# The even layer's token-major products with 512 moving weight columns, ahead of alternating queries and keys

## The chip, the cores and the metric

One Trainium2 chip, 8 cores, each running the same program on its own inputs: cores 0 to 3 on the long sequence (512 tokens), cores 4 to 7 on the short one (256 tokens, laid down twice to fill 512). No core sends anything to another. The metric is the device time of one execution in microseconds, taken on the slowest of the 8 cores; lower is better. The median of several runs is what is compared.

## The reference, cut to what matters

A two-layer encoder in float32, 1024 features, run once on each sequence. The change lies in layer 0, the even layer:

```python
def even_mixer(h, w_in, ..., w_out, lam_init):
    z = h @ w_in                                   # 1024 -> 3104 columns
    aq, ak, av, bq, bk, bv, bg, blr = split_cols(z, EVEN_IN_SIZES)
    ...
    a_out = diff_attention(aq.reshape(B, T, 4, 2, 64), ak.reshape(B, T, 4, 2, 64),
                           av.reshape(B, T, 4, 128), lam, sub_g, lam_init)
    ...                                            # lg_f, lg_b: logsigmoid(low-rank gates) / 16
    o = gla_direction(q, k, v, lg_f) + flip_t(gla_direction(flip_t(q), flip_t(k), flip_t(v), flip_t(lg_b)))
    b_out = rmsnorm(o, gla_norm_g) * silu(bg)      # gated linear attention in chunks of 64
    mix = concatenate([a_out, b_out])
    return mix @ w_out
```

`av`, `bv` and `bg` are 512 columns each, `aq` and `ak` also; `bq` and `bk` 256 each, the low-rank gate 32. A modulation vector `silu(c) @ w_mod + b_mod` scales and shifts every norm. After the mixer come a residual, a norm and a gated feed-forward layer, then layer 1.

## The kernel before, in words

Every product is made in three TensorE passes (high part by high part, high by low, low by high), so each weight tile is first loaded raw by SP's DMA queue, its high part is then rounded off by ScalarE (`split_piece`, line 1623) and the low part is the difference on VectorE (line 2106). A weight tile is a "unit"; `plan_units` (line 95) gives the units their order and their places in a ring of 8 slots of 4 KB per partition. A slot's next load (`load`, line 757) waits in SP's queue until the last unit that read the slot has been multiplied, and so does its split: ScalarE and VectorE split at fixed points of their own programs (`split_to(u.i - 2)` ahead of a unit, `split_to(u.i - 1)` half-way in a token-major unit), and there they wait for the data to land with all that they have queued behind.

Units of kind "feature" are 128 weight columns, held still while 512 tokens move (line 1093): 24 matmuls of 512 columns. Units of kind "token" are 256 weight columns that move against a tile of 128 tokens held still (line 1055): 4 tiles of 24 matmuls of 256 columns, and the result is token-major. The even layer's order is `bqk0` (4 feature units), `lowrank0`, `bv0` (2 token units), `aq0` (4), `ak0` (4), `bg0` (2 token), `av0` (2 token), then the output product `outb0` (8 units of half depth) and `outa0` (8).

The rest of the layer is cut into steps, written as generators (`mix_even`) that run in step on TensorE, ScalarE and VectorE: 14 gate steps (for each of 4 combinations: logits at line 1240, absolute value, exponential and logarithm on ScalarE at 1823 to 1825, a scan on VectorE, three more exponentials, a turn at line 1246), 14 state steps (line 1277 on TensorE, 2451 and 2454 on VectorE), 17 value steps (1290, 1302, 1308), 7 turning steps (1234), and 26 attention steps: 22 rounds and 4 turns. A round scores one tile of one head (1341), turns the weights of two rounds before (1350) and applies those of three rounds before (1361); after a head's four tiles a square root on ScalarE (1785) and its scaling follow. `place` (line 549) says after which slot of which unit a step stands; a slot is half of a feature unit or half of a token tile. TensorE runs its program in order, so a step that has to wait holds the product behind it.

Beside this 16 "half" steps (`half_steps`, lines 1016 and 2165) bring in the rest of the modulation: GpSimd's DMA queue loads 768 KB for each into one of two buffers (`half_raw`), TensorE multiplies it (line 1025), and after eight of them VectorE copies the sum (`half_rows`, line 2170) and TensorE turns it (line 1031). Before the even layer ends, GpSimd's queue also brings `x` back from memory (line 907), once the last value step is through.

Of the kernel before, what the change touches and what calls it, by code (L numbers as in the profile page):

```python
# [94 lines left out]
def plan_units():  # L95
# [4 lines left out]
    slots_of_kind = {"token": 2, "feature": 1, "narrow": 0, "wide": 4, "rows": 2}  # L100
# [14 lines left out]
    for name, count, kind, ks in (("bqk0", 4, "feature", KD), ("lowrank0", 1, "narrow", KD), ("bv0", 2, "token", KD),  # L115
                                  ("aq0", 4, "feature", KD), ("ak0", 4, "feature", KD), ("bg0", 2, "token", KD),
                                  ("av0", 2, "token", KD), ("outb0", KD, "feature", KD // 2), ("outa0", KD, "feature", KD // 2)):
        add(name, range(count), kind, ks)
# [23 lines left out]
def build(nc, w, y_out):  # L142
# [7 lines left out]
    with ctx:  # L150
# [55 lines left out]
        half_raw = [at(f"half_raw{b}", Z + (9 + 6 * b) * KB, [P, MOD_HALF]) for b in range(2)]  # L206
        half_rows = at("half_rows", Z + 21 * KB, [P, HALF_COLS])
# [161 lines left out]
        groups_of = {"feature": 1, "narrow": 1, "token": TILES, "wide": 1, "rows": 1}  # L369
# [12 lines left out]
        for u in units:  # L382
# [9 lines left out]
            if u.kind in ("token", "wide"):  # L392
# [12 lines left out]
            for m in range(groups_of[u.kind]):  # L405
                keys = (u.banks[m],) if u.kind in ("token", "wide") else (2 * u.pair, 2 * u.pair + 1)
# [95 lines left out]
        def slots_of(u):  # L502

            return {"token": 2 * TILES, "wide": 4}.get(u.kind, 2)
# [6 lines left out]
            ("bqk0", 2, (0, 1)), ("bqk0", 3, (0, 1)), ("lowrank0", 0, (0, 1)), ("bv0", 0, (1, 3, 5, 7)), ("bv0", 1, (1, 3, 5, 7)),  # L511
            ("aq0", 0, (0, 1)), ("aq0", 1, (1,)), ("aq0", 2, (0,))) for slot in slots]
# [224 lines left out]
        def _(sp):  # L737
# [75 lines left out]
            columns("aq0", src, 0)  # L813
            columns("ak0", src, 512)
# [166 lines left out]
        def _(pe):  # L981
# [216 lines left out]

            def wide_unit(u, stationary, mix=None, before=None):
# [37 lines left out]
            def mix_even():  # L1237
# [30 lines left out]
                for by, count in phase["bv0"][1].free[-1:]:  # L1268
                    pe.wait_ge(free[by], count)
# [64 lines left out]
                def a_scores(it):  # L1334
# [3 lines left out]
                    pe.wait_ge(mix_lo, turns[0])  # L1338
                    for c in range(2):
# [13 lines left out]
                def a_values(it):  # L1353
                    t, h = ATT_ITERS[it]
                    by, count = phase["av0"][h // 2].free[-1]
# [243 lines left out]
        def _(act):  # L1599
# [43 lines left out]
            def run(us, take, mix=None):  # L1643

                for u in us:
                    split_to(u.i - 2)
                    if u.kind == "token":
                        for t in range(TILES):
# [4 lines left out]
                            mix_steps(u, 2 * t + 1, mix)  # L1653
                    elif u.kind == "wide":
# [26 lines left out]
            def take_tokens(dest, f=ACT.Copy, scale=None):  # L1681

                def take(u, t):
                    act.wait_ge(group_full, u.g0 + t + 1)
                    fn(dest(u.n, t), bank[u.banks[t]][:, 0:UNIT], f, scale=1.0 if scale is None else scale[:, t:t + 1]).then_inc(free_act, 1)
                return take
# [330 lines left out]
            run(phase["bv0"], take_tokens(lambda n, t: z_bv[:, n, t, :], scale=valid_cols), mix)  # L2017
            run(phase["aq0"], take_features(lambda n: z_a[:, n, :], lambda n: A_QK ** -0.5 / SLOPES[n]), mix)
            run(phase["ak0"], take_features(after_halves(lambda n: z_a[:, 4 + n, :]), lambda n: 1.0), mix)
            run(phase["bg0"], take_tokens(lambda n, t: z_bg[:, n, t, :], ACT.Silu), mix)  # L2020
            run(phase["av0"], take_tokens(lambda n, t: z_av[:, n, t, :]), mix)
# [63 lines left out]
        def _(dve):  # L2085
# [100 lines left out]
            def run(us, take=None, mix=None, split_behind=False):  # L2186

                for u in us:
# [6 lines left out]
                    for slot in range(n):  # L2195
# [10 lines left out]
                        if u.kind in ("token", "wide") and slot == slots_of(u) // 2 - 1:  # L2206
# [200 lines left out]
            def mix_even():  # L2407
# [67 lines left out]
                for f in range(N_TURN):  # L2475
# [4 lines left out]
                    if 1 <= f <= 4:  # L2480
                        h = f - 1
                        for by, count in phase["bg0"][h // 2].free[-1:]:
# [284 lines left out]
            run(phase["bv0"] + phase["aq0"] + phase["ak0"] + phase["bg0"] + phase["av0"], None, mix)  # L2767
# [62 lines left out]
```

## Time and profile before

| | us |
|---|---|
| median of the 3 runs shown | 1046.6 |
| lowest and highest of them | 1036.35, 1051.04 |
| profiled execution: span of its slowest core (core 3) | 1036.9 |
| spans of its 8 cores | 1018.8 to 1036.9 |
| TensorE busy, share of the span | 933.9, 90% |
| VectorE, ScalarE, GpSimd busy | 652.2, 435.1, 139.6 |

The page gives no other time for the profiled execution than its spans; the slowest core's is 9.7 us under the median of the runs and 0.5 us over the lowest. The page reads from the top: how long each engine was busy, then the span in 40 slices, then the chain of work that ended last, then the costliest groups. The even layer's mixing lies between about 62 us (first product) and 372 us (end of `outa0`) of the span.

### The profile page before, as it was taken

The numbers are of one execution on the slowest core, as the hardware profiler recorded it, in microseconds if no ns is written. First come the engines' busy times: TensorE is split into PE (matmuls) and PEld (weight loads), VectorE is DVE, ScalarE is ACT, GpSimd is POOL, SyncE is SP. The second block draws the span as 40 slices with busy tenths as digits, with TensorE's granted clock in tenths as the row PEclk, the third lists the DMA queues.
The fourth block names the chain that finished last, engine by engine and source line by source line (L and its number), as shares of the span: only waits on it lengthen the run. The fifth ranks groups of instructions, "written<-read, shape, count | busy, mean of one in ns | idle before, by whom it ended". The sixth has DMA issues, their size and how long they took to land.

```text
span 1036.9 us, 12830 instructions; the slowest of 8 cores (1018.8 to 1036.9 us)
## 1 busy us (share of the span) xinstructions
PE 933.9 (90%) x4917; PEld 743.3 (72%) x4917; DVE 652.2 (63%) x1084; ACT 435.1 (42%) x736; POOL 139.6 (13%) x153
## 2 busy tenths in 40 slices
PE   4469999998989899999999999999997999679896
PEld 2145767887766687787888888888885797457775
DVE  3452553424668698787878775233789654489775
ACT  4332762323666454222123222222554645357663
POOL 3001110000000001111111111000039101143220
PEclk9579999998989999999999999999999999979989
DMA  8977552102011346676767774322233414769991
GB/s 257 300 212 236 181 172 82 42 21 102 21 32 41 93 142 183 203 226 218 223 212 217 220 222 118 95 82 82 64 122 120 165 41 162 238 220 305 306 305 45
DMA packets 153781, 164.10 MB, mean 158 GB/s; under 512 B 8577, under 2 KB 133698, under 8 KB 152442
## 3 DMA queue, kind: packets, MB, share of 16 engines
q1 hardware_dynamic: 142018, 114.33, 36.6%
q0 software_dynamic: 11552, 46.86, 13.5%
q10 hardware_dynamic: 152, 2.10, 0.6%
q8 instruction: 39, 0.64, 0.3%
q14 instruction: 20, 0.16, 0.1%
HBM read 160.63 MB, written 2.64 MB: 157 GB/s over the span
## 4 chain that ended last, share of the span: by engine, by line
PE 58%; DVE 15%; DMA 9%; SPq 7%; ACT 7%; issue 4%; DVEq 0%; ACTq 0%
PE bank L1093 34%; PE bank L1055 7%; SPq L763 6%; DVE w_lo L2106 4%; PE bank L1561 3%; DMA raw<-in_odd_w_out 3%; ACT w_hi L1623 2%; DMA raw<-in_ffn_w_gu 2%; DVE late_acc L2133 2%; PE bank L1341 1%; PE bank L1582 1%; DMA late_raw<-in_w_mod 1%; PE bank L1361 1%; PE bank L1209 1%; DMA raw<-in_even_w_out 1%
## 5 line engine op out<-in xcount | busy, mean ns | idle before, releaser
L2106 DVE TENSOR_TENSOR w_lo<-raw,w_hi 128x1024 fp32r<-128x1024 f32 (+2 forms) x191 | 238.2, 1274 | 99.6 <-ACT w_hi L1623 99.4
L1623 ACT ACTIVATE w_hi<-raw 128x1024 fp32r<-128x1024 f32 (+2 forms) x206 | 199.9, 1008 | 106.1 <-DMA raw<-in_ffn_w_gu 85.6
L1093 PE MATMUL bank<-hs_hi,w_hi 128*128 128x512 f32 x432 | 172.4, 399 | 12.1 <-ACT z_b L1677 9.0
L1093 PE MATMUL bank<-hs_lo,w_hi 128*128 128x512 f32 x432 | 169.3, 392 | 0.0
L1093 PE MATMUL bank<-hs_hi,w_lo 128*128 128x512 f32 x432 | 169.1, 391 | 0.0
L1093 PEld LDWEIGHTS bank<-hs_hi,w_hi 128*128 128x128 f32 x432 | 81.6, 189 | 36.0 <-DVE w_lo L2106 10.1
L1055 PE MATMUL bank<-w_hi,hs_hi 128*128 128x256 f32 x320 | 97.4, 304 | 0.4 <-DVE w_lo L2106 0.3
L1093 PEld LDWEIGHTS bank<-hs_hi,w_lo 128*128 128x128 f32 x432 | 81.7, 189 | 17.4
L1093 PEld LDWEIGHTS bank<-hs_lo,w_hi 128*128 128x128 f32 x432 | 81.7, 189 | 15.8
L1055 PE MATMUL bank<-w_lo,hs_hi 128*128 128x256 f32 x320 | 91.3, 285 | 0.0
L1055 PE MATMUL bank<-w_hi,hs_lo 128*128 128x256 f32 x320 | 91.1, 285 | 0.0
L2133 DVE SCALAR_TENSOR_TENSOR late_acc<-late_raw,c_cols,late_acc 128x512 f32<-128x512 f32 x98 | 73.6, 751 | 23.0 <-DMA late_raw<-in_w_mod 20.3
L891 POOL DMA_DIRECT2D late_raw<-in_w_mod x56 | 39.8, 712 | 340.2 <-DVE late_acc L2133 209.4
L1093 PE MATMUL bank<-act_hi,w_hi 128*128 128x512 f32 x176 | 69.0, 392 | 1.9 <-DVE act_lo L2404 1.9
L1055 PEld LDWEIGHTS bank<-w_hi,hs_hi 128*128 128x128 f32 x320 | 62.0, 194 | 12.1 <-issue 9.9
L1808 ACT ACTIVATE act_hi<-prod 128x512 fp32r<-128x512 f32 x22 | 13.9, 633 | 133.2 <-DVE prod L2401 128.0
L1093 PE MATMUL bank<-act_lo,w_hi 128*128 128x512 f32 x176 | 68.5, 389 | 0.0
L1093 PE MATMUL bank<-act_hi,w_lo 128*128 128x512 f32 x176 | 68.5, 389 | 0.0
L1055 PEld LDWEIGHTS bank<-w_lo,hs_hi 128*128 128x128 f32 x320 | 62.1, 194 | 0.2
L1055 PEld LDWEIGHTS bank<-w_hi,hs_lo 128*128 128x128 f32 x320 | 62.0, 194 | 0.0
L967 POOL TENSOR_TENSOR w_lo<-raw,w_hi 128x1024 fp32r<-128x1024 f32 x15 | 38.6, 2581 | 150.5 <-ACT w_hi L1623 150.5
L2375 DVE SCALAR_TENSOR_TENSOR x<-bank,mod,x 128x512 f32<-128x512 f32 x40 | 29.9, 749 | 35.1 <-PE bank L1093 33.0
(394 smaller groups left out, 1601.3 us busy)
## 6 DMA issues: line engine op xcount, KB each, us to landing
late_raw<-in_w_mod POOLq DMA_DIRECT2D x56, 512.0 KB, 5.1
raw<-in_ffn_w_gu SPq DMA_DIRECT2D x88, 256.0 KB, 4.1
raw<-in_ffn_w_gu SPq DMA_DIRECT2D x22, 1024.0 KB, 12.0
half_raw<-in_w_mod POOLq DMA_DIRECT2D x16, 768.0 KB, 5.6
raw<-in_ffn_w_down SPq DMA_DIRECT2D x22, 512.0 KB, 10.0
wide<-in_w_mod SPq DMA_DIRECT2D x8, 1024.0 KB, 18.6
raw<-in_ffn_w_down SPq DMA_DIRECT2D x32, 256.0 KB, 4.3
raw<-in_even_w_in SPq DMA_DIRECT2D x24, 256.0 KB, 6.9
```

The costliest lines, as they stand in the source:

```text
L763: sp.dma_start(dst, src).then_inc(raw_loaded[u.first], 16)
L891: pool.dma_start(late_raw[m % 2][:], src).then_inc(mod_loaded[m % 2], 16)
L967: nc.gpsimd.tensor_tensor(lo, r, hi.bitcast(F32), ALU.subtract).then_inc(pool_made, 1)
L1055: last = mm(out, stationary[a], moving[b], start=(k == 0 and n == 0), stop=(k == K - 1 and n == 2))
L1093: last = mm(pair(u.pair), wk[a], operand(o, k), start=(k == 0 and n == 0), stop=(k == u.ks - 1 and n == 2))
L1209: last = mm(bank[u.banks[0]][:], stationary[a][:, k, :], slot_of((w_hi, w_lo)[b], u)[:, k * WIDE:(k + 1) * WIDE], start=(k == 0 and n == 0 ...
L1561: last = mm(bank[u.banks[0]][:], (n_hi, n_lo)[a][:, k, :], slot_of((w_hi, w_lo)[b], u)[:, k * WIDE:(k + 1) * WIDE], start=(k == 0 and n == ...
L1623: fn(hi, r, ACT.Copy).then_inc(hi_ready, 1)
L1808: fn(act_hi[:, j, :], prod[:], ACT.Copy).then_inc(act_hi_ready, 1)
L2106: v.tensor_tensor(lo, r, hi.bitcast(F32), ALU.subtract).then_inc(lo_ready, 1)
L2133: ins = v.scalar_tensor_tensor(acc, late_raw[m % 2][:, kk, :], c, acc, ALU.mult, ALU.add)
L2375: last = v.scalar_tensor_tensor(x[:, f, :], pair(u.pair), mod[l][:, gate + f, 0:1], x[:, f, :], ALU.mult, ALU.add)
```

## The change

The three token-major products become one unit each of a new kind, "tokens": 512 weight columns in 4 slots, 4 tiles of 24 matmuls of 512 columns into a whole bank, evicted 512 wide. They stand directly behind the low-rank gate, in the order `bv0`, `bg0`, `av0`. The queries and keys follow as one series of 8 feature units, `aqk0`: queries of head 0, keys of head 0, queries of head 1, and so on. A slot of the new unit is two of the 8 depth steps of a tile, so a unit has 16. The steps are placed anew: 10 gate steps in `bv0`, the other 4, all state steps (two to a slot) and 4 value steps in `bg0`, 13 value steps and 3 turning steps in `av0`, 4 turning steps and 12 attention rounds in `aqk0`, the remaining attention steps in `outb0` from its second unit on. A score waits for its head's keys. The half steps stand in `bv0` and `bg0`, and their buffers move to where the queries and keys will be written.

```diff
-    slots_of_kind = {"token": 2, "feature": 1, "narrow": 0, "wide": 4, "rows": 2}
+    slots_of_kind = {"token": 2, "tokens": 4, "feature": 1, "narrow": 0, "wide": 4, "rows": 2}
...
-    for name, count, kind, ks in (("bqk0", 4, "feature", KD), ("lowrank0", 1, "narrow", KD), ("bv0", 2, "token", KD),
-                                  ("aq0", 4, "feature", KD), ("ak0", 4, "feature", KD), ("bg0", 2, "token", KD),
-                                  ("av0", 2, "token", KD), ("outb0", KD, "feature", KD // 2), ("outa0", KD, "feature", KD // 2)):
+    for name, count, kind, ks in (("bqk0", 4, "feature", KD), ("lowrank0", 1, "narrow", KD), ("bv0", 1, "tokens", KD),
+                                  ("bg0", 1, "tokens", KD), ("av0", 1, "tokens", KD), ("aqk0", 2 * A_HEADS, "feature", KD), ("outb0", KD, "feature", KD // 2), ("outa0", KD, "feature", KD // 2)):
...
-        half_raw = [at(f"half_raw{b}", Z + (9 + 6 * b) * KB, [P, MOD_HALF]) for b in range(2)]
-        half_rows = at("half_rows", Z + 21 * KB, [P, HALF_COLS])
+        half_raw = [at(f"half_raw{b}", Z + 6 * b * KB, [P, MOD_HALF]) for b in range(2)]
+        half_rows = at("half_rows", Z + 12 * KB, [P, HALF_COLS])
...
-            ("bqk0", 2, (0, 1)), ("bqk0", 3, (0, 1)), ("lowrank0", 0, (0, 1)), ("bv0", 0, (1, 3, 5, 7)), ("bv0", 1, (1, 3, 5, 7)),
-            ("aq0", 0, (0, 1)), ("aq0", 1, (1,)), ("aq0", 2, (0,))) for slot in slots]
+            ("bqk0", 2, (0, 1)), ("bqk0", 3, (0, 1)), ("lowrank0", 0, (0, 1)), ("bv0", 0, (1, 3, 5, 7, 9, 11, 13, 15)),
+            ("bg0", 0, (1, 3, 5, 7))) for slot in slots]
...
-        for n in range(2):
-            place("bv0", n, (1, 3, 5, 7))
-        for n, slots in enumerate(((0, 1), (1,), (0, 1), (0,))):
-            place("aq0", n, slots)
-        for n in range(4):
-            place("ak0", n, (0, 0, 1, 1) if n < 3 else (0, 0, 1))
-        for n in range(2):
-            place("bg0", n, range(8))
-        for n in range(2):
-            place("av0", n, range(8))
-        for n in range(KD):
-            place("outb0", n, (0, 1))
+        place("bv0", 0, (1, 2, 4, 5, 7, 8, 10, 11, 13, 14))
+        place("bg0", 0, (0, 1, 3, 4))
+        for slot in range(5, 12):
+            place("bg0", 0, (slot, slot))
+        place("bg0", 0, range(12, 16))
+        place("av0", 0, range(16))
+        for n in range(2 * A_HEADS):
+            place("aqk0", n, (0, 1))
+        for n in range(1, KD):
+            place("outb0", n, (0, 1) if n < KD - 1 else (0,))
         place("outa0", 0, (0,))
...
+            for u in phase["aqk0"]:
+                c = u.n % 2 * A_HEADS * 2 * A_QK + u.n // 2 * P
+                dst = slot_of(raw, u).rearrange("p (k c) -> p k c", k=KD)
+                load(u, [(dst[:, k:k + KD // 2, :], src[:, k:k + KD // 2, c:c + P]) for k in (0, KD // 2)])
...
+            def tokens_unit(u, mix):
+                for t in range(TILES):
+                    wait_free(u, t)
+                    for k in range(KD):
+                        if t == 0 and k % 2 == 0:
+                            weights_split(u, k // 2)
+                        last = split_product(bank[u.banks[t]][:], k, KD,
+                                             [h[:, k, t * P:(t + 1) * P] for h in (h_hi, h_lo)],
+                                             [slot_of(wt, u)[:, k * WIDE:(k + 1) * WIDE] for wt in (w_hi, w_lo)])
+                        if k == KD - 1:
+                            last.then_inc(group_full, 1)
+                        if k % 2:
+                            half_steps(u, 4 * t + k // 2)
+                            mix_steps(u, 4 * t + k // 2, mix)
+                after(u)
...
                     pe.wait_ge(mix_lo, turns[0])
+                    by, count = phase["aqk0"][2 * h + 1].free[0]
+                    pe.wait_ge(free[by], count)
...
-            token_units(phase["bv0"], mix)
-            feature_units("aq0", mix=mix)
-            feature_units("ak0", mix=mix)
-            token_units(phase["bg0"], mix)
-            token_units(phase["av0"], mix)
+            for name in ("bv0", "bg0", "av0"):
+                tokens_unit(phase[name][0], mix)
+            feature_units("aqk0", mix=mix)
...
+                    elif u.kind == "tokens":
+                        for t in range(TILES):
+                            for slot in range(4 * t, 4 * t + 3):
+                                mix_steps(u, slot, mix)
+                            take(u, t)
+                            if t == 1:
+                                split_to(u.i - 1)
+                            mix_steps(u, 4 * t + 3, mix)
...
-                        if u.kind in ("token", "wide") and slot == slots_of(u) // 2 - 1:
+                        if u.kind in ("token", "tokens", "wide") and slot == slots_of(u) // 2 - 1:
                             split_to(u.i - 1)
```

## Rows read from the trace of the kernel before

**Rows 1.** Stretch of the output product: us, busy (instructions) per engine, granted clock, DMA.
```profile
291.00:343.00 52.00, 45.78 (x242) 33.10 (x241) 38.20 (x118) 32.85 (x83) 0.00 (x0) 0.93 0.13 39
```
**Rows 2.** TensorE's waits from 60 to 375 us: in total, times, longest.
```profile
PE bank L1093 <- ACT z_b L1677: 9.0, 1, 9.0
PE bank L1361 <- DVE z_a L2517: 6.0, 4, 3.4
PE bank L1234 <- DVE turned_lo L2326: 4.1, 1, 4.1
PE bank L1031 <- DVE half_rows L2170: 1.5, 2, 1.0
```
**Rows 3.** Timeline of TensorE (start, duration): first of a run, and what follows.
```profile
192.55 0.39 PE L1055 MATMUL bank<-w_hi,hs_hi 128*128 128x256 f32 x1
...
194.16 0.71 PE L1290 MATMUL bank<-q_e,k_e 64*128 64x128 f32 x4
...
195.81 0.39 PE L1055 MATMUL bank<-w_hi,hs_hi 128*128 128x256 f32 x1
...
295.47 0.47 PE L1093 MATMUL bank<-turned_hi,w_hi 128*128 128x512 f32 x1
...
297.03 1.13 PE L1341 MATMUL bank<-z_a 64*128 64x512 f32 x4
```
**Rows 4.** Timeline of TensorE: twelve feature matmuls between two state steps.
```profile
164.27 0.50 PE L1093 MATMUL bank<-hs_hi,w_hi 128*128 128x512 f32 x1
...
167.21 0.68 PE L1277 MATMUL bank<-z_bv,kd_tok 64*64 64x128 f32 x16
```
**Rows 5.** Timelines of ScalarE and VectorE: two split pieces each, and two state steps.
```profile
122.63 2.00 ACT L1623 ACTIVATE w_hi<-raw 128x1024 fp32r<-128x1024 f32 x2
...
167.91 1.12 DVE L2454 SCALAR_TENSOR_TENSOR states<-states,decay,bank 128x128 f32<-128x128 f32 x4 [2.60 <-PE bank L1277]
168.95 2.35 DVE L2106 TENSOR_TENSOR w_lo<-raw,w_hi 128x1024 fp32r<-128x1024 f32 x2
```
**Rows 6.** Memory traffic in two windows, columns as in Rows 1 (last: GB/s).
```profile
113.00:122.00 9.00, 9.00 (x71) 6.61 (x74) 3.03 (x4) 6.34 (x9) 1.05 (x2) 1.00 0.82 251
130.90:139.90 9.00, 8.12 (x49) 5.16 (x52) 4.60 (x6) 5.51 (x10) 1.06 (x2) 1.00 0.95 311
```
**Rows 7.** Timelines of VectorE, TensorE and ScalarE: the gate chain, by start.
```profile
98.93 0.48 DVE L2410 MEMSET restart<- 128x512 bf16 x1
...
100.61 1.12 PE L1240 MATMUL bank<-low,gk_w 32*128 32x512 f32 x2
...
101.84 0.75 DVE L2423 TENSOR_SCALAR gt<-bank,v_cols 128x512 f32<-128x512 f32 x1 [1.44 <-PE bank L1240]
...
102.62 0.63 ACT L1823 ACTIVATE gt<-gt 128x512 f32<-128x512 f32 x1 [2.21 <-DVE gt L2423]
...
104.72 0.85 PE L1025 MATMUL bank<-half_raw,c_pad 128*32 128x384 f32 x8
...
109.05 0.53 DVE L2170 COPY half_rows<-bank 128x384 f32<-128x384 f32 x1
...
115.71 0.63 ACT L1823 ACTIVATE gt<-gt 128x512 f32<-128x512 f32 x1 [2.14 <-DVE gt L2423]
...
122.36 0.69 DVE L2437 TENSOR_TENSOR gt<-gt 128x512 f32<-128x512 f32 x1
```
**Rows 8.** DMA issues: GpSimd's that brings back x: KB, us to landing.
```profile
x<-x_kept POOLq DMA_DIRECT2D x1, 2048.0 KB, 10.5
```
**Rows 9.** The chain that ended last, at 241 us: start, length.
```profile
241.37 10.31 DMA raw<-in_even_w_out
```
**Rows 10.** Stretches behind two of TensorE's waits, columns as in Rows 1.
```profile
254.92:259.00 4.08, 4.08 (x19) 4.08 (x20) 1.26 (x2) 0.69 (x1) 0.00 (x0) 0.50 0.00 0
306.00:311.00 5.00, 4.78 (x16) 4.12 (x17) 2.53 (x9) 1.81 (x6) 0.00 (x0) 0.50 0.00 2
```
**Rows 11.** Timeline of ScalarE at the first head's square root.
```profile
299.40 1.28 ACT L1785 ACT_TABLE_LOAD   x1
```

More of the change, by code:

```diff
@@ L367, in build @@
         NORM_AT = {1: (0, 1), 2: (1, 0)}
-        groups_of = {"feature": 1, "narrow": 1, "token": TILES, "wide": 1, "rows": 1}
+        groups_of = {"feature": 1, "narrow": 1, "token": TILES, "tokens": TILES, "wide": 1, "rows": 1}
         g = 0
@@ L391, in build @@
                 by = "act"
-            if u.kind in ("token", "wide"):
+            if u.kind in ("token", "tokens", "wide"):
                 n = groups_of[u.kind]
@@ L405, in build @@
             for m in range(groups_of[u.kind]):
-                keys = (u.banks[m],) if u.kind in ("token", "wide") else (2 * u.pair, 2 * u.pair + 1)
+                keys = (u.banks[m],) if u.kind in ("token", "tokens", "wide") else (2 * u.pair, 2 * u.pair + 1)
                 u.before.append(sorted({bank_user[key] for key in keys if key in bank_user}))
@@ L502, in slots_of @@
         def slots_of(u):
-            return {"token": 2 * TILES, "wide": 4}.get(u.kind, 2)
+            return {"token": 2 * TILES, "tokens": 4 * TILES, "wide": 4}.get(u.kind, 2)
         mods_at, sums_at, done_at = {}, {}, {}
@@ L812, in _ @@
             columns("bv0", src, 2048)
-            columns("aq0", src, 0)
-            columns("ak0", src, 512)
             columns("bg0", src, 2560)
             columns("av0", src, 1024)
+            for u in phase["aqk0"]:
+                c = u.n % 2 * A_HEADS * 2 * A_QK + u.n // 2 * P
+                dst = slot_of(raw, u).rearrange("p (k c) -> p k c", k=KD)
+                load(u, [(dst[:, k:k + KD // 2, :], src[:, k:k + KD // 2, c:c + P]) for k in (0, KD // 2)])
             columns("outb0", rows(w["even_w_out"][0][D // 2:, :]), 0)
@@ L1267, in mix_even @@
                 pe.wait_ge(kd_taken, 4)
-                for by, count in phase["bv0"][1].free[-1:]:
+                for by, count in phase["bv0"][0].free[-1:]:
                     pe.wait_ge(free[by], count)
@@ L1354, in a_values @@
                     t, h = ATT_ITERS[it]
-                    by, count = phase["av0"][h // 2].free[-1]
+                    by, count = phase["av0"][0].free[-1]
                     pe.wait_ge(free[by], count)
@@ L1685, in take, with take_all_tokens @@
                     fn(dest(u.n, t), bank[u.banks[t]][:, 0:UNIT], f, scale=1.0 if scale is None else scale[:, t:t + 1]).then_inc(free_act, 1)
+                return take
+            def take_all_tokens(dest, f=ACT.Copy, scale=None):
+                def take(u, t):
+                    act.wait_ge(group_full, u.g0 + t + 1)
+                    fn(dest[:, :, t, :], bank[u.banks[t]][:].rearrange("p (n c) -> p n c", n=2), f,
+                       scale=1.0 if scale is None else scale[:, t:t + 1]).then_inc(free_act, 1)
                 return take
@@ L2016, in _ @@
             act.wait_ge(masks_loaded, 16 * 3)
[L2017 to L2021, printed above, removed]
+            run(phase["bv0"], take_all_tokens(z_bv, scale=valid_cols), mix)
+            run(phase["bg0"], take_all_tokens(z_bg, ACT.Silu), mix)
+            run(phase["av0"], take_all_tokens(z_av), mix)
+            run(phase["aqk0"], take_features(after_halves(lambda n: z_a[:, n % 2 * A_HEADS + n // 2, :]),
+                                             lambda n: 1.0 if n % 2 else A_QK ** -0.5 / SLOPES[n // 2]), mix)
             run(phase["outb0"], take_nothing, mix)
@@ L2481, in mix_even @@
                         h = f - 1
-                        for by, count in phase["bg0"][h // 2].free[-1:]:
+                        for by, count in phase["bg0"][0].free[-1:]:
                             dve.wait_ge(free_act, count)
@@ L2766, in _ @@
             run(phase["bqk0"] + phase["lowrank0"])
-            run(phase["bv0"] + phase["aq0"] + phase["ak0"] + phase["bg0"] + phase["av0"], None, mix)
+            run(phase["bv0"] + phase["bg0"] + phase["av0"] + phase["aqk0"], None, mix)
             run(phase["outb0"], residual(G1, 0), mix)
```

## Prediction

> **What bounds the kernel now.** I read the busy shares first, then the stage that the change touches by windows, then TensorE's waits, and last the timelines around each wait. In the even layer's mixing TensorE is the engine that does not rest: even in the stretch of the output product, where it waits most, it is busy 45.8 of 52.0 us against 38.2 of VectorE and 32.9 of ScalarE [rows 1]. Its program is in order, so what counts is its work plus its waits. The waits to see [rows 2]: 9.0 us in `bqk0` for an eviction by ScalarE; 4.1 us for a turned head; 6.0 us in four pieces for the attention's outputs, 3.4 of them in one; 1.5 us for the half steps' sums. The dearer ones cost more than they last: for 4.08 and 5.00 us behind the 4.1 and the 3.4 TensorE was granted 0.50 of its clock, the lower level of 1.2 GHz [rows 10], which loses half of those stretches, 2.0 and 2.5 us. So the change is worth what it takes from TensorE's work, plus the old waits it removes, less the new ones.
>
> **The change part by part.**
>
> *The wide products.* 576 matmuls of 256 columns become 288 of 512. Twelve of the narrow ones, from the first to what follows, take 194.16 - 192.55 = 1.61 us; six of 512 in the output product take 297.03 - 295.47 = 1.56 us [rows 3]. There are 48 such slots before and after, so 48 x 0.05 = -2.4 us, all of it on TensorE's path. That row has features moving and another source of weights, so the bounds are -2.4 and 0. The Trainium skill ("TensorE: Matmul & The Clock Gate", Wait — 56ns, not 53.3ns?) gives a fixed 2.5 ns or so for each matmul on top of its columns; by that, as an estimate, halving the count saves 288 x 2.5 ns = 0.7 us, and the sum below would be 1.7 us higher. The evictions halve in number too, but ScalarE does them beside the products, with 19 us of the 52 idle [rows 1]; were it full, a bank would come free later by one eviction, and the step placement leaves each bank four tiles. Six fewer load instructions in SP's queue wait behind the same matmuls and cost nothing.
>
> *The first load.* `bv0`'s pieces were split as each half of the unit landed; now the splits wait for the whole, and ScalarE does four pieces of 1.0 us [rows 5] behind the last landing where it did two. The 9.0 us wait [rows 2] ends behind these, so it grows by 2.0 at most, by 0 if longer runs of memory land that much sooner. I take +1.5, nearer the row.
>
> *The gates.* `bg0` needs slots 0 to 3 together, so its 2.1 MB start only when the last unit of `bqk0` is done, and ScalarE and VectorE reach its splits ahead of `bv0`, with the whole gate chain queued behind. The logits stand at 100.6 us [rows 7]; before them lie three runs of 12 matmuls (2.94 us each, [rows 4]) and four half products of 0.8 us, so the load starts at 88.6, or 90.1 with the shift above. Its duration is the dearest unknown. Alone, at 311 GB/s [rows 6], 6.7 us; with three half loads of 0.79 MB shared in at 251 GB/s [rows 6], 17.8 us. With two of them at 311 GB/s it is 3.7 / 0.311 = 11.8 us, which I take: it lies near the 10.5 us that another transfer of this size took [rows 8]. It lands at 101.9. Then four pieces: VectorE follows one piece behind ScalarE, 1.0 + 4 x 1.18 = 5.7 us [rows 5]; its memsets of 1.5 us (two of 0.48) and the bias of 0.78 come next [rows 7], so the first absolute value starts 8.0 us after landing, at 109.9, instead of 102.6. From that start to the end of the half steps' sum it took 109.58 - 102.62 = 7.0 us [rows 7]: 116.9. TensorE reaches the turn of that sum at 100.6 + 1.5 + 1.05 + 2.94 + 0.8 + 2.94 = 109.8 and waits 7.1 us (2.0 to 13.1 by the bounds of the load).
>
> From there TensorE runs along the gate chain. Absolute value to absolute value is 13.1 us of which 2.1 was waiting, so 11.0; from there to the subtraction's end 123.05 - 115.71 = 7.3 us [rows 7], and with the last exponential and the copy 8.6. The third logits wait for that copy, 19.6 us after the first absolute value; TensorE, with one logits, its slots, two half products and a turn in between, is there after 18.3. That is 1.3 us, and the fourth logits the same. Together 7.1 + 2.6 new, less the old 1.5 [rows 2]: +8.2 us.
>
> *The states.* Two state steps stand in each slot, VectorE's part of them 1.12 us [rows 5], which a slot of 1.56 hides. But `av0`'s four pieces are split in the middle of `bg0`: VectorE is held some 7.3 us after the second tile's end (2.6 us of states and turn, then 4 x 1.18), and the step two slots on needs it 4.9 us after. TensorE waits 2.8 us less what reordering spares; bounds 0, and 4.8 with a slow clock behind (2.0). I add no slow clock: both waits that show one [rows 10] were longer. +2.8.
>
> *The values.* `aqk0`'s first four pieces fall in the middle of `av0`. A slot and a value step are 3.26 us [rows 3], twice as long as a state slot, so two slots cover 6.4 us against some 7.6 of splitting and masking: +1.2 (0 to 3).
>
> *The turns.* The old 4.1 us came of ScalarE, and VectorE behind it, standing at a split whose load had been issued at 241.37 and landed 10.31 us later [rows 9], behind GpSimd's return of `x`, 2 MB in 10.5 us [rows 8]. That load is gone from there, with its 2.0 us of slow clock. Late next are `aqk0`'s last four units: issued at `av0`'s end, some 4.5 us behind the return of `x`, they land from 6.0 us after that end on and need 2.1 / 0.27 = 8 us more, so both engines are through the splits at 16.4, and two low parts later at 18.2 the first score may start; TensorE gets there after five half units of 2.94 and two turns, at 15.6. New wait 2.6 (0 if the loads run beside the return, 8 plus 2.0 at 251 GB/s and strictly in turn). 2.6 - 6.1 = -3.5. The keys' wait that a score gets has its eviction half a unit earlier: nothing, unless ScalarE is held as above.
>
> *The attention.* Twelve rounds move beside feature halves of 2.94 us instead of 1.61 or 1.56. VectorE needs 38.2 / 16 = 2.4 us for a step [rows 1], less than the filler alone, so no round waits. The 3.4 us wait followed the first head's square root, with its table load of 1.28 us [rows 11] and the one behind it; that round now stands in the last unit of `aqk0`. It goes with its 2.5: -5.9 us (0 if the wait only moves). The later heads' waits stay.
>
> The sum: -2.4 + 1.5 + 8.2 + 2.8 + 1.2 - 3.5 - 5.9 = +1.9 us on the 1036.9 of the profiled execution, 1038.8. That execution is 9.7 us under the median of the three runs, so against the median, 1046.6 + 1.9 = **1048.5 us**.
>
> **The rivals.** A: the loads come early. `bg0` at 6.7 us, no wait in states, values or turns: -2.4 + 0 + 3.1 + 0 + 0 - 6.1 - 5.9 = -11.3, 1035.3. For it: memory is far from full in the later stages (39 GB/s, [rows 1]). Against it: the half loads run at that very time.
>
> B: slots of four hold both splitting engines. One mechanism: the loads of `bg0` and of `aqk0`'s last units share memory packet by packet with GpSimd's large transfers, whose pieces are longer. Then 13.1 + 2.6 - 1.5 = 14.2 in the gates, 2.0 slow clock more behind the states, 10.0 - 6.1 = +3.9 at the turns: -2.4 + 2.0 + 14.2 + 4.8 + 1.2 + 3.9 - 5.9 = +17.8, 1064.4. For it: 256 KB at 241.37 took as long as the 2 MB beside it [rows 8, 9]. Against it: `bg0`'s runs are 2 KB instead of 512 B. It decides from a load of some 15 us on. The Trainium skill ("DMA: Bandwidth & Descriptors", Queues, rings and completion order) states that each DMA engine goes round its queues packet by packet; those rows agree with it, and it is why B keeps its chance.
>
> C: the change does not do what it says for the attention: the wait behind the square root moves with it instead of vanishing, +1.9 + 5.9 = +7.8, 1054.4. For it: ScalarE and VectorE do the same work in the same order; against it the longer filler.
>
> **How the numbers follow.** Forecast 0.47, A 0.25, B 0.13, C 0.15. The likeliest case alone, with the unknowns half-way to their bounds, is 1042 to 1055. The range takes in A's end and most of B, 1036 to 1063; outside lies a part of A and of B, together under 2 in 10. A measurement of this kernel tells about 2%, 21 us, from no change: faster by more would need more than A gives (0.03); slower by more needs B with its other terms at their bounds too (0.05); within 2% is 0.92.
>
> **What would show it.** In the changed kernel's timeline: a wait of TensorE before the first turn of the half sum of 2 to 13 us, ended by the copy of it, with ScalarE idle for a load ahead of `bv0`'s first gate step; one of about 3 us in the middle of `bg0`; none of 4 us at a turned head; no wait over 1 us for an attention output at the first root; a slot of the wide products at 1.56. The forecast falls if the first of these is missing (A), if that wait passes 11 us or the first score waits over 6 (B), or if the narrow and wide slots differ by over 0.2 us either way.

## The result

The changed kernel took 1055.2 us (median of 4 runs) against 1042.1 before: a ratio of 1.0133, with a 95% interval of 1.0091 to 1.0175, so 13.9 us (9.5 to 18.2) slower. That is inside the range of the prediction and inside what was called no change, but the forecast of +1.9 us lies below the interval. In two of the four comparisons below (e1 to e4, e9 and e10) the runs, those of the kernel before too, took some 30 us longer, by the traces behind the even layer at a granted clock of about 0.9, and in all but one case too few undisturbed runs were left for an interval. So the experiments are told apart by a **stretch** that each trace, of one execution, holds for all eight cores: from the end of the last matmul of the low-rank product to the end of the last matmul of `outa0`. It holds the same work in every kernel, but that e1, e5, e7 and e11 move one half product of 0.8 us into it, and that e11 leaves out splitting work and e12 loading. Its median over the cores was 274.1 us before (271.0 to 276.1) and 285.7 after (284.8 to 291.7): +11.6, nearly the whole loss.

The page after, its head:

```profile
span 1052.4 us, 12238 instructions; the slowest of 8 cores (1039.4 to 1052.4 us)
...
PE 945.1 (90%) x4629; PEld 732.1 (70%) x4629; DVE 652.5 (62%) x1084; ACT 433.2 (41%) x724; POOL 138.2 (13%) x153
```

TensorE's busy time rose by 11.2 us (6.7 of them in the stretch) though its work did not: a matmul at half clock counts as busy for twice as long. TensorE's waits of this core (5) in the stretch, columns as in [rows 2]:

```profile
PE bank L1024 <- DMA half_raw<-in_w_mod: 8.5, 2, 5.4
PE bank L1030 <- DVE half_rows L2203: 4.5, 1, 4.5
PE bank L1380 <- DVE z_a L2550: 2.7, 1, 2.7
PE bank L1111 <- DVE x L2408: 2.3, 1, 2.3
PE bank L1294 <- DVE states L2487: 2.2, 1, 2.2
PE bank L1257 <- ACT kd_tok L1847: 1.4, 1, 1.4
PE bank L1380 <- ACT diff_t L1911: 1.4, 2, 0.7
```

L1024 is the half product, L1030 the turn of the half sum, L1380 the applying of a head's weights, L1111 the start of `outa0`, L1294 a state step, L1257 a gate step's logits. The 4.1 us for a turned head and the 3.4 of the first square root [rows 2] are gone. New are 8.5 us for `half_raw` in two waits of 5.4 and 3.1, the 4.5 at the half sum, the 2.2 at the states. Windows behind these waits, columns as in [rows 1]:

```profile
102.50:108.00 5.50, 5.42 (x17) 3.35 (x18) 0.02 (x1) 1.11 (x2) 0.53 (x1) 0.50 0.71 235
122.00:128.40 6.40, 6.40 (x14) 3.79 (x15) 3.51 (x6) 4.49 (x8) 0.00 (x0) 0.50 0.01 3
160.40:166.20 5.80, 5.80 (x20) 3.78 (x21) 0.00 (x0) 0.55 (x1) 0.00 (x0) 0.50 0.40 158
180.00:186.40 6.40, 6.35 (x33) 4.44 (x34) 2.76 (x10) 0.00 (x0) 0.00 (x0) 0.50 0.00 0
342.20:348.00 5.80, 5.10 (x31) 4.28 (x32) 4.87 (x14) 3.91 (x11) 0.00 (x0) 1.00 0.17 48
364.30:367.80 3.50, 3.44 (x11) 2.79 (x12) 0.00 (x0) 0.00 (x0) 0.00 (x0) 0.52 0.02 6
```

Behind the waits of 5.4, 4.5, 3.1 and 2.2 us TensorE worked at 0.50, the level of 1.2 GHz, for 5.5 to 6.4 us, behind the 2.3 at `outa0` for 3.5; behind the 2.7 at 342 not at all. Half of each such stretch is lost: 2.8 + 3.2 + 2.9 + 3.2 + 1.7 = 13.8 us, against 4.5 in the two stretches before [rows 10]: +9.3. By the windows of the whole stretch TensorE stood still for 291.8 - 267.9 = 23.9 us in this core, against 14.9 in the profiled core of before: +9.0. The clock cost as much as the waits. Core 1 looks the same (its stretch is 291.4 us). In the six other cores, at 284.8 to 288.1, TensorE waited 4.7 to 5.6 us in all for `half_raw` and 4.3 to 6.9 at the half sum, and behind the 2.2 at the states the clock stayed at 1.00 in four of them.

Where the first of these comes from stands in the DMA issues: around 80 to 88, and the three loads issued at 90 to 91.

```profile
half_raw<-in_w_mod POOLq DMA_DIRECT2D x3, 768.0 KB, 4.5
...
raw<-in_even_w_in SPq DMA_DIRECT2D x2, 1024.0 KB, 12.0
half_raw<-in_w_mod POOLq DMA_DIRECT2D x1, 768.0 KB, 11.5
```

A half load that takes 4.5 us takes 11.5 beside `bg0`'s load, and the half product behind it stands in TensorE's program ahead of `bv0`. The timelines of the three engines from there, by start:

```profile
102.58 1.51 PE L1024 MATMUL bank<-half_raw,c_pad 128*32 128x384 f32 x8 [5.36 <-DMA half_raw<-in_w_mod]
...
106.89 3.90 ACT L1640 ACTIVATE w_hi<-raw 128x1024 fp32r<-128x1024 f32 x4 [9.05 <-DMA raw<-in_even_w_in]
...
107.98 4.63 DVE L2139 TENSOR_TENSOR w_lo<-raw,w_hi 128x1024 fp32r<-128x1024 f32 x4 [32.77 <-ACT w_hi L1640]
...
114.95 0.63 ACT L1856 ACTIVATE gt<-gt 128x512 f32<-128x512 f32 x1 [4.16 <-DVE gt L2456]
...
121.37 0.53 DVE L2203 COPY half_rows<-bank 128x384 f32<-128x384 f32 x1
...
121.96 0.90 PE L1030 MATMUL bank<-ident,half_rows 128*128 128x128 f32 x3 [4.46 <-DVE half_rows L2203]
...
174.85 4.62 DVE L2139 TENSOR_TENSOR w_lo<-raw,w_hi 128x1024 fp32r<-128x1024 f32 x4
...
179.40 1.63 DVE L2487 SCALAR_TENSOR_TENSOR states<-states,decay,bank 128x128 f32<-128x128 f32 x6
```

ScalarE stood 9.05 us for the load, both engines split, and the gate chain began at 114.95 instead of 102.62 [rows 7]; TensorE waited at 121.96 for the copy queued in that chain. At 174.85 the same happens to the states, behind `av0`'s four pieces.

### The profile page after: what moved, and what is told of

Its sections match the earlier page's. It is cut to its first block, busy times and chain, and to the rows that moved or that the text cites. A ratio compares the mean times of both kernels' runs of the same rounds, so it can differ in the third digit from the quotient of the medians.

```text
span 1052.4 us, 12238 instructions; the slowest of 8 cores (1039.4 to 1052.4 us)
## 1 busy us (share of the span) xinstructions
PE 945.1 (90%) x4629; PEld 732.1 (70%) x4629; DVE 652.5 (62%) x1084; ACT 433.2 (41%) x724; POOL 138.2 (13%) x153
## 4 chain that ended last, share of the span: by engine, by line
PE 60%; DVE 12%; DMA 12%; ACT 5%; SPq 5%; issue 3%; POOL 3%; DVEq 0%; ACTq 0%
PE bank L1092 33%; PE bank L1054 9%; DVE w_lo L2139 4%; DMA raw<-in_even_w_in 4%; DMA raw<-in_ffn_w_gu 3%; SPq L760 3%; PE bank L1578 3%; DMA late_raw<-in_w_mod 2%; ACT w_hi L1640 2%; DVE late_acc L2166 2%; DMA raw<-in_odd_w_out 2%; PE bank L1360 2%; PE bank L1599 1%; PE bank L1380 1%; POOL x_sel L933 1%
## 5 line engine op out<-in xcount | busy, mean ns | idle before, releaser
L1054 PE MATMUL bank<-w_hi,hs_hi 128*128 128x256 f32 (+1 forms) x224 | 84.3, 377 | 0.0
L1054 PE MATMUL bank<-w_lo,hs_hi 128*128 128x256 f32 (+1 forms) x224 | 77.3, 345 | 0.0
L1054 PE MATMUL bank<-w_hi,hs_lo 128*128 128x256 f32 (+1 forms) x224 | 76.7, 342 | 0.0
L1841 ACT ACTIVATE act_hi<-prod 128x512 fp32r<-128x512 f32 x22 | 13.9, 632 | 131.7 <-DVE prod L2434 117.0
L1054 PEld LDWEIGHTS bank<-w_hi,hs_hi 128*128 128x128 f32 x224 | 44.9, 200 | 19.3 <-issue 14.9
L1054 PEld LDWEIGHTS bank<-w_hi,hs_lo 128*128 128x128 f32 x224 | 44.7, 199 | 4.9
L1054 PEld LDWEIGHTS bank<-w_lo,hs_hi 128*128 128x128 f32 x224 | 45.1, 201 | 3.2
## 6 DMA issues: line engine op xcount, KB each, us to landing
raw<-in_ffn_w_gu SPq DMA_DIRECT2D x22, 1024.0 KB, 11.5
```

The costliest lines, as they stand in the source:

```text
L1054: last = mm(out, stationary[a], moving[b], start=(k == 0 and n == 0), stop=(k == K - 1 and n == 2))
L1841: fn(act_hi[:, j, :], prod[:], ACT.Copy).then_inc(act_hi_ready, 1)
```

## The experiments

Four theories of the loss. **M**: the loads of four slots. **S**: the splits in a block ahead of the gate chain. **W**: the wide matmuls. **O**: the order. **Q** and **G** came up on the way: the wait in `bqk0`, and the pace of the gate chain. First a table of what all of them gave (times are medians; those of one comparison share the kernel before).

| | us, beside before | ratio (95%) | stretch, us |
|---|---|---|---|
| the change | 1055.2, 1042.1 | 1.0133 (1.0091 to 1.0175) | 285.7 |
| e1_halves | 1080.8, 1075.0 | none | 279.5 |
| e2_latesplit | 1087.6, 1075.0 | none | 287.8 |
| e3_narrow256 | 1091.7, 1075.0 | 1.0154 (1.0004 to 1.0304) | 289.8 |
| e4_order_pairs | 1075.5, 1075.0 | none | 275.3 |
| e5_spread | 1051.7, 1045.5 | 1.0038 (0.9999 to 1.0076) | 279.4 |
| e6_bvlate | 1049.8, 1045.5 | 1.0032 (0.9996 to 1.0069) | 286.2 |
| e7_all | 1034.5, 1045.5 | 0.9859 (0.9781 to 0.9937) | 275.0 |
| e8_before_bvlate | 1037.2, 1045.5 | 0.9894 (0.9831 to 0.9956) | 274.8 |
| e9_pairs_all | 1071.6, 1076.8 | none | 271.9 |
| e10_pairs_relaxed | 1072.2, 1076.8 | none | 275.9 |
| e11_shortsplit | 1048.2, 1048.4 | 1.0036 (0.9996 to 1.0075) | 277.1 |
| e12_lightload | 1057.5, 1048.4 | 1.0076 (1.0051 to 1.0101) | 280.2 |

The edit of e6 and e8 lies ahead of the stretch, so these two tell how well it repeats from one execution to the next: 286.2 beside the changed kernel's 285.7, and 274.8 beside 274.1 before.

**e3_narrow256: is it the width?**

```diff
-                    for k in range(KD):
+                    for n, k in [(n, k) for n in range(2) for k in range(KD)]:
...
-                        last = split_product(bank[u.banks[t]][:], k, KD,
+                        last = split_product(bank[u.banks[t]][:, n * UNIT:(n + 1) * UNIT], k, KD,
```

> The changed kernel in its order and with its loads, splits and steps, but each tile's product made as two runs of 24 matmuls of 256 columns into the two halves of the bank: 576 narrow matmuls instead of 288 wide ones. M: the waits stay, TensorE works 0 to 2.4 us longer (48 slots by 0.05): 1055 to 1058. S the same. W: the time falls by 10 us or more, to 1045 or less, and the waits get shorter.

The loss stays with narrow products, so W falls; the stretch is even 4.1 us longer, in part by longer waits at the half sum (7.5 us in its slowest core, 3). Two whole slots in a row, changed kernel and this one; the start of the first matmul, and of the half product that follows:

```profile
139.53 0.50 PE L1054 MATMUL bank<-w_hi,hs_hi 128*128 128x512 f32 x1
...
142.52 0.85 PE L1024 MATMUL bank<-half_raw,c_pad 128*32 128x384 f32 x8
```

```profile
150.07 0.38 PE L1054 MATMUL bank<-w_hi,hs_hi 128*128 128x256 f32 x1
...
153.13 0.85 PE L1024 MATMUL bank<-half_raw,c_pad 128*32 128x384 f32 x8
```

Twelve wide matmuls take 2.99 us, the twenty-four narrow ones 3.06: over 24 such pairs of slots the width saves 24 x 0.07 = 1.7 us.

**e4_order_pairs: is it the order?** `bv0`, `bg0` and `av0` as two units of two slots each, in the new order, with the same steps in the same slots.

```diff
-                tokens_unit(phase[name][0], mix)
+                token_units(phase[name], mix)
```

> The new order, steps and half steps, but the three token-major products in two units of two slots each, 256 columns wide, as in the kernel before. The first half of bg0 can then load two units earlier, in 1 MB pieces, and the splits come two at a time. M: waits for half_raw and half_rows below 2 us each and at most one stretch of half clock among them: 12 to 18 us less than the changed kernel, 1037 to 1043. S: the same. Rival O (the order itself costs: the gate chain ahead of the queries, two state steps to a slot): 1050 or more, with the waits in the states and at the gates as in the changed kernel.

275.3: 10.4 of the 11.6 us are gone, and O falls but for a rest of 1.2, not much more than the stretch repeats to. Its waits in the stretch (core 5):

```profile
PE bank L1260 <- ACT kd_tok L1850: 4.0, 2, 2.7
PE bank L1383 <- DVE z_a L2553: 2.7, 1, 2.7
PE bank L1114 <- DVE x L2411: 2.3, 1, 2.3
PE bank L1027 <- DMA half_raw<-in_w_mod: 2.0, 1, 2.0
```

`half_raw` is down from 8.5 to 2.0 us and the states wait for nothing; what is new is 4.0 us at the gates' logits. The products are narrow here too, but e3 showed that the width is not the cause. So the loss hangs on the unit of four slots, whose load cannot start until all four are free, is split as one block, and whose slots come free together. The next four take that apart.

**e1_halves: the half steps moved out of the way.**

```diff
-            ("bqk0", 2, (0, 1)), ("bqk0", 3, (0, 1)), ("lowrank0", 0, (0, 1)), ("bv0", 0, (1, 3, 5, 7, 9, 11, 13, 15)),
-            ("bg0", 0, (1, 3, 5, 7))) for slot in slots]
+            ("bqk0", 2, (0, 1)), ("bqk0", 3, (0, 1)), ("bv0", 0, (1, 3, 5, 7, 9, 11, 13, 15)),
+            ("bg0", 0, (7, 9, 11, 13, 15)), ("av0", 0, (1,))) for slot in slots]
```

> The changed kernel with its half steps moved out of the way of the two large loads: none beside the low-rank product, eight places in bv0 as before, then bg0 from slot 7 on and one in av0. Theory M (the loads of four slots, 2.1 MB each, share memory with the half loads, so that TensorE waits 5.4 and 3.1 us for half_raw, and hold ScalarE and VectorE, so that it waits 4.5 us for half_rows; each of these is followed by about 6 us at half clock): all three waits fall below 1 us and three stretches of half clock go with them, 8.5 + 4 + 9 = about 21 us less than the changed kernel, 1034 us, 8 below the kernel before. Rival S (the splits of bg0 ahead of the gate chain are the cause, not the memory): the two waits for half_raw go, but TensorE still stands 4 us or more at the gates' logits or the turn, with a stretch of half clock: 14 less, 1041. Rival W (the 512-wide products themselves are slower beside the steps): no change over 5 us, 1050 to 1055.

Both waits for `half_raw` are gone, and the stretch is 6.2 us shorter, although one half product of 0.8 us moved into it. But core 5 still waits here:

```profile
PE bank L1263 <- DVE gt L2456: 4.5, 1, 4.5
...
PE bank L1030 <- DVE half_rows L2203: 2.0, 1, 2.0
PE bank L1257 <- ACT kd_tok L1847: 1.4, 1, 1.4
```

M expected these to go too; S expected them to stay, and they did. M was too simple. S's time did not come either: it put the kernel level with the one before, and the stretch is still 5.4 us above it.

**e12_lightload: the bytes of one load.** `bg0` loads only its last quarter and all four pieces are split from it, so three quarters of its weights are left out; everything waits for the same events.

```diff
+                    load(u, [(dst[:, k:z, :], src[:, k:z, first + u.n * c:first + (u.n + 1) * c])
+                             for k, z in ((6, 7), (7, 8)) ] if name == "bg0" else
...
+            return r[:, slice(3 * n, 4 * n) if u.name == "bg0" else q], hi[:, q], lo[:, q]
```

> The changed kernel with three quarters of bg0's load left out: 0.5 MB instead of 2.1, all four pieces split from that quarter; splits, half loads and steps where they are. Same stretch. M (the bytes of that one load hold up the half loads and land too late for the gate chain): the wait for half_raw at the low-rank product, 3.6 to 5.4 us by core, falls below 1.5, the load lands some 10 us earlier, the 4.5 us at half_rows falls below 2, and two stretches of half clock go with them: 271 to 275. Rival (not the bytes but the place of the splits): the wait for half_raw goes, the one at half_rows stays or grows by as much: 280 or more.

The load lands in 3.5 us, the wait at the low-rank product falls to 0.45 us in core 5, the one at the half sum to 2.8; the stretch is 280.2. That is the rival's time (280 or more), while the waits lie between: M wanted both small, the rival wanted the one at the half sum to stay.

```profile
PE bank L1026 <- DMA half_raw<-in_w_mod: 5.3, 2, 4.9
PE bank L1032 <- DVE half_rows L2205: 2.8, 1, 2.8
...
PE bank L1296 <- DVE states L2489: 2.2, 1, 2.2
```

So 1.5 MB of traffic at this point cost 5.5 us. The 4.9 is the second wait for `half_raw`, beside `av0`'s load, which was left whole; core 5 is the worst here, and in the others all waits for `half_raw` come to 1.5 to 3.0 us. The states behind `av0`'s splits are as they were.

**e11_shortsplit and e2_latesplit: the splits.** e11 is e1_halves with `bg0`'s pieces cut to 64 of 1024 columns, and TensorE reads the high part of the old contents in the low part's place; e2 is the change with `bg0`'s splits in the middle of `bv0`.

```diff
-            q = slice(piece * n, (piece + 1) * n)
+            q = slice(piece * n, piece * n + (64 if u.name == "bg0" else n))
```

> e1_halves with the work of bg0's splits left out: each of its four pieces is split over 64 of its 1024 columns, and TensorE takes the high part of the old contents in the low part's place; loads, waits and matmul counts stay. Measured in the stretch from the low-rank product's end to outa0's end, median of the 8 cores (274.1 us before, 285.7 in the changed kernel, 279.5 in e1_halves). S (what e1_halves still lacks is the time that ScalarE and VectorE split bg0 ahead of the gate chain): the gate chain starts 4 us earlier, the waits of 4.5 us at the turn of kd and 2.0 at the half sum go with a stretch of half clock: 268 to 272. Rival G (the gate chain's own pace is the bound, wherever it starts): the waits only move to later rounds, 276 or more.

```diff
-                    split_to(u.i - 2)
+                    split_to(u.i - (3 if u.name == "bv0" else 2))
```

> The changed kernel with ScalarE's and VectorE's splits of bg0 moved from ahead of bv0's first gate step to the middle of bv0; loads and half steps as they are. M: the waits for half_raw, 5.4 and 3.1 us, stay with their slow clock, the 4.5 us at half_rows goes with some 3 us of slow clock behind it, but the third gate round meets the splits and gives back up to 4.7: 1048 to 1053. S: with the gate chain free of the splits the whole loss of the gates goes, 14 us or more: 1041 or less. W: 1050 to 1055.

Without the splitting work the stretch falls by 2.4 to 277.1, not by 8. In the median of the eight cores the wait at the turn of `kd` shrinks from 4.4 to 0.7 us, while the one at the half sum grows from 2.2 to 3.6. That is G's time (276 or more) and not S's: the splitting work ahead of the chain is worth about 2 us here, and most of the wait only moves. Moved into the gate chain the splits cost as much as ahead of it: in e2 the half sum waits 1.2 us instead of 4.5, but the logits 5.3 instead of 1.4 (slowest core, 1), and the stretch is 287.8.

**e5_spread: one piece at a time.** e1_halves with e2's edit and, beside it:

```diff
+        pieces_at = {"bv0": (6, 9, 12, 15), "bg0": (11, 12, 13, 14)}
...
+                        if slot in pieces_at.get(u.name, ()):
+                            split_to(u.i - 1, 1)
```

> The kernel with the half steps moved (e1_halves) and, besides, the splits of the two large loads one piece at a time: bg0's after slots 6, 9, 12 and 15 of bv0, av0's after slots 11 to 14 of bg0. In e1_halves the even layer from the low-rank product's end to outa0's end took 279 us (292 in the changed kernel, 274 to 276 before), with waits of 4.5 us at the turn of kd, 2.0 at the half sum, 1.1 at the states. M with S (what is left is the splits in one block of four pieces): these three go, and with them one or two stretches of half clock, 7.6 + 4 = 11 us less: 268 us in that stretch, and 6 to 9 us less than the kernel before over all. Rival (the waits move to the later gate rounds, because each piece still stands in the chain of ScalarE and VectorE): the third and fourth logits wait 3 us and more, 275 or above in that stretch, no faster than before.

The rival was right: 279.4, the same as e1. The states wait no more, but every piece of `bg0` now stands inside a gate round on both engines, and TensorE waits 4.0 us at the half sum and 2.9 at the logits (core 2). At these places a piece makes the chain longer; whether others would hide it was not tried.

**e6_bvlate and e8_before_bvlate: the old wait in `bqk0`.** `bv0`'s splits behind `bqk0`'s evictions, in the changed kernel and in the kernel before.

```diff
+            if u.name == "bv0":
+                u.split_after = phase["bqk0"][2].i
```

> The changed kernel with one edit that has nothing to do with the new units: the splits of bv0, which stand ahead of bqk0's first evictions in ScalarE's and VectorE's programs, are moved behind bqk0's last one. Theory Q (the 8.7 us wait for z_b in bqk0 is ScalarE standing at bv0's load with the eviction queued behind): the wait goes with some 2 us of half clock, 9 to 11 us less than the changed kernel, so 2 to 5 above the kernel before. Rival (the eviction waits for something else, or the half loads take the place of that wait): 4 us less at most, with waits for half_raw in bqk0.

> The kernel before with e6_bvlate's edit alone. Q: its 9.0 us wait goes with 2.0 us of half clock: 9 to 11 us less than the kernel before; it tells how much of e7_all owes nothing to the change. Rival: 4 us less at most.

Q holds: the wait of 9 us for `z_b` falls to 0.6 (e6, core 1) and 1.7 (e8, core 5).

```profile
PE bank L1094 <- ACT z_b L1704: 0.6, 1, 0.6
...
PE bank L1095 <- ACT z_b L1679: 1.7, 1, 1.7
```

From `bqk0`'s first matmul to the end of the low-rank product it is, in the median of the cores, 35.5 us instead of 45.5, and 38.3 instead of 44.9 in the kernel before, where `half_raw` takes 3.6 back (core 5). The edit makes the kernel before faster by 1.1%, and takes some 10 us off the changed one (1.0133 to 1.0032 of the kernel before).

**e7_all, e9_pairs_all, e10_pairs_relaxed: put together.** e7 is e5 with e6's edit and the attention's steps in `outb0` one slot later; e9 is e4 with the same two; e10 is e9 with the gate steps at the old pace and, to make room for them, turning steps two to a slot in `aqk0`.

```diff
-            place("outb0", n, (0, 1) if n < KD - 1 else (0,))
+            place("outb0", n, (0, 1) if n > 1 else (1,))
```

```diff
-        place16("bv0", (1, 2, 4, 5, 7, 8, 10, 11, 13, 14))
-        place16("bg0", (0, 1, 3, 4))
+        place16("bv0", (1, 3, 5, 7, 9, 11, 13, 15))
+        place16("bg0", (1, 3, 5, 7, 9, 10))
```

> e5_spread with e6_bvlate's edit, and the attention's steps in outb0 one slot later (the free slot at its start instead of at its end), so that the last head's scaling does not stand ahead of the residual that TensorE waits for at outa0 (2.3 us, with 2 us of half clock behind). If the three causes add up: e5's 6 to 9, 10 for the first wait and 3 for the last, 19 to 22 us less than the kernel before, about 2%. Rival (TensorE, ahead of its feeders, meets the next limit: the half loads, which take 4 us each): 10 us less at most.

> The new order with the products in units of two slots (e4_order_pairs), with the two edits that e7_all has beside the spread splits: bv0's splits behind bqk0's evictions, and the attention's steps in outb0 one slot later. If the losses are those that the traces show (9 us and 2 of half clock for the first wait, 2.3 us and 2 at outa0 of which about 3 come back): 12 to 15 us less than the kernel before, that is a ratio of 0.986 to 0.989, the same as e7_all with its wide products. Rival: the gate chain, which TensorE meets sooner, takes it back: 5 us less at most.

> e9_pairs_all with the gate steps at the pace of the kernel before: eight in bv0's odd slots and six in bg0 at slots 1, 3, 5, 7, 9 and 10, the states two to a slot from slot 11 on, three value steps and the turns two to a slot in aqk0. Theory G (TensorE runs along the gate chain of ScalarE and VectorE, about 11 us to a round, when three steps stand in five slots): the waits at the logits, 2.7 us for the third or fourth and 1.3 for another in e4_order_pairs, go, with one stretch of half clock: 4 to 6 us less than e9_pairs_all. Rival (a fuller aqk0 makes the turns and the first scores wait, or the states come late): as much again or slower than e9_pairs_all.

e7 beats both kernels, the kernel before by 1.4% and the changed one by about 2.7% (0.9859 / 1.0133), but not by the 19 to 22 us expected: waits of 4.0 and 4.8 us at the gates remain (core 2). e8, which has nothing of the change, is at 0.9894 with an interval that overlaps e7's, and their stretches are alike (274.8 and 275.0): what the change itself adds to e7 was not shown. e9 has the shortest stretch of all, but by the medians it is 5.2 us under the kernel before, without an interval, where 12 to 15 had been expected. Its waits (core 3):

```profile
PE bank L1262 <- ACT kd_tok L1852: 2.9, 2, 1.5
PE bank L1385 <- DVE z_a L2555: 2.6, 3, 1.1
PE bank L1029 <- DMA half_raw<-in_w_mod: 1.8, 1, 1.8
PE bank L1116 <- DVE x L2413: 1.0, 1, 1.0
```

With the steps one slot later the 2.7 us behind the second head's root and the 2.3 at `outa0` are back at the old 0.6 to 1.1 and 1.0: the place of the free slot was their cause. In e10 the logits wait for nothing, as G said, but a fuller `aqk0` gives it back, and the stretch is 4.0 us longer than e9's, as the rival had it (core 3):

```profile
PE bank L1256 <- DVE q_e L2523: 4.1, 1, 4.1
...
PE bank L1365 <- DVE neg_max L2537: 1.4, 1, 1.4
```

## Why the prediction was off by 12 us

The forecast time looks nearer than it was: 1048.5 us stood on a median of 1046.6 before, and the median with the result is 1042.1. What counts is +1.9 against +13.9.

Step by step, against the two profiled cores (spans 1052.4 and 1036.9, +15.5):

- **Wide products**, -2.4 forecast: about -1.7 by e3's rows, 1.7 / 288 = 6 ns for each matmul saved. The estimate from the 2.5 ns of the Trainium skill ("TensorE: Matmul & The Clock Gate", Wait — 56ns, not 53.3ns?) was 0.7; the rows lie between it and the forecast.
- **First load**, +1.5: 8.7 us instead of 9.0 in these cores; in the median of the eight the wait grew by 1.1, and the time up to the end of the low-rank product by 0.6. Its mechanism was right, as e6 and e8 show.
- **Gates**, +8.2: this step failed. The load was issued at 89.9 (forecast 90.1) and landed at 106.8 (101.9); the first absolute value came 8.1 us after the landing (8.0). All that was priced, but in one direction only: `bg0`'s load slowed by the half loads, never the half loads slowed by it, nor the half product standing in TensorE's program behind one of them. TensorE therefore lost 5.4 us before it met the gate chain, and waited 4.5 there where 7.1 had been forecast; the logits took 1.4 once, not 1.3 twice. And the half clock behind the waits (6.0 us lost in two stretches) was in no term, although [rows 10] had shown it behind waits of this size. Together 5.4 + 4.5 + 1.4 + 6.0, less the old 1.5 [rows 2] and an old 0.9 for `half_raw`: +14.9.
- **States**, +2.8: a wait of 2.2, in the place and by the mechanism forecast. "I add no slow clock" was wrong in this core: 3.2 more (cores 0, 3, 4 and 7 kept 1.00 there). The term also missed `av0`'s load, which made the half product in `bg0` wait 3.1 and 2.9 more in the clock. +11.4 in all.
- **Values**, +1.2: nothing.
- **Turns**, -3.5: -6.1. No first score waited in this core (1.7 and 2.0 us in cores 3 and 7).
- **Attention**, -5.9: the first head's root moved away from the wait, as forecast. But the later waits did not "stay": 4.1 us instead of 2.6, and 2.3 instead of 1.0 at `outa0` with 1.7 of clock behind. So C, that the wait moves, was half true: -5.9 + 1.5 + 1.3 + 1.7 = -1.4.

The sum of what was measured: -1.7 - 0.3 + 14.9 + 11.4 - 6.1 - 1.4 = +16.8, close to the +15.5 of the spans.

**The rivals.** A fell. B, the loads sharing memory, was the nearest: its condition, a load of some 15 us, was met with 16.9. But its own sign, a wait of over 11 us at the half sum, did not come, and that its +17.8 lies near the +15.5 is partly luck: its 14.2 in the gates came as 14.9, but by other waits than it named, its 4.8 in the states was 11.4, its +3.9 at the turns -6.1. The Trainium skill ("DMA: Bandwidth & Descriptors", Queues, rings and completion order) has each DMA engine go round its queues packet by packet; the half load's 4.5 and 11.5 us agree with it, and it is a rule about both queues, which the price of B used for one. Most of the signs to look for came: ScalarE idle ahead of the gate chain, 4.5 us before the first turn of the half sum, none at a turned head or the first root. None of them looked at the half loads.

**What stays open.** The parts do not add up one by one: e1 takes 6.2 us off, e12 5.5, e11 2.4 on top of e1, and all three shorten partly the same waits. That four slots are the cause is shown by e4 together with e3; how the 10.4 us divide between late loads, blocked splits and late release of slots is not. Nor is the rest of 1.2 explained. That the half clock comes of the waits is read from its place behind them; no run took the clock by itself.

## What to carry to other kernels

When a transfer grows, list every other queue that is busy while it runs, and for each the instruction that waits for it and what stands behind that in an in-order engine: price the sharing in both directions. A larger unit of work is also a larger unit of loading, of preparing and of releasing: here the wider matmul was worth about 1.7 us and the coarser unit cost some 12 (the 10.4 of e4 are what is left of that after the gain). A wait of the bounding engine is to be priced with the slower stretch that follows wherever the trace has shown one, and the dearest old wait deserves a look of its own: taking it away made the kernel before faster by 1.1%, while no run here shows a gain from the change.

## What the runs showed of the hardware

- The granted clock fell to 0.50 behind waits of TensorE as short as 2.2 us (at 180) and for up to 6.4 us, yet stayed at 1.00 behind one of 2.7 (at 342). In other cores it went the other way: core 3 kept 1.00 behind the same 2.2 us at the states, and core 0 fell behind the 2.8 that it waited where core 5 waited 2.7, but not behind one of 3.2 for `half_raw`. The length of the wait alone does not tell; what else does was not tried. Core 0, behind its 3.2 and its 2.8 us, columns as in [rows 1]:

```profile
98.20:102.00 3.80, 3.75 (x20) 2.28 (x20) 0.00 (x0) 0.00 (x0) 0.53 (x1) 1.00 0.97 265
331.90:336.00 4.10, 4.10 (x16) 3.58 (x17) 2.17 (x7) 1.81 (x6) 0.00 (x0) 0.58 0.00 0
```

- A 768 KB load by GpSimd's queue took 4.5 us by itself and 11.5 beside 2.1 MB of SP's; 0.5 MB in the place of the 2.1 left it at 6.6.
